# The token mixer's gate projection behind the S5 output product, v's first weight split between the last two S5 input tiles, y added behind one key tile, and the second FFN's first weight split behind the head norm

## The chip, the cores and the metric

The kernel runs as one program on the 8 NeuronCores of one Trainium2 chip. No core talks to another: each has its own tokens, and all read the same weights from memory. The metric is the device time in microseconds (us) of the slowest core. Each core has five engines that run beside one another and meet only at semaphores: TensorE (PE in the profile, its weight loads PEld), VectorE (DVE), ScalarE (ACT), GpSimd (POOL) and SyncE (SP), which here issues all DMAs, one after another in program order.

## The reference

One decoder layer (depth 1) with a prompt of 512 tokens and 8 sequences of 4 sampled tokens, width 1024, in float32:

```
h = modulate(rmsnorm(x, norm_ffn1), sh1, sc1)
x = x + 0.5 * g1 * swiglu(h, ffn1_w_in, ffn1_w_out)
h = modulate(rmsnorm(x, norm_mix), sh2, sc2)
u, q, k, v, g = jnp.split(h @ w_in_mix, IN_SPLITS, axis=-1)
y_s5, h_re, h_im = s5_scan(u, ...)                 # complex diagonal state, 32 groups of 64
y_s5 = jax.nn.gelu(y_s5)
glu_a, glu_b = jnp.split(y_s5 @ s5_w_glu, 2, axis=-1)
s5_out = glu_a * jax.nn.sigmoid(glu_b)
ret, s_new = retention_chunked(rotary(q), rotary(k) * RET_DK ** -0.5, v, s0)
ret_out = jax.nn.silu(g) * head_norm(ret)
x = x + g2 * (jnp.concatenate([s5_out, ret_out], axis=-1) @ w_out_mix)
h = modulate(rmsnorm(x, norm_ffn2), sh3, sc3)
x = x + 0.5 * g3 * swiglu(h, ffn2_w_in, ffn2_w_out)
```

and a last modulated RMS norm. sh, sc and g are products of a conditioning vector with `w_ada`.

## The kernel before

Each core answers for 80 tokens of its own (`OS`), but also carries the 432 tokens behind them through FFN1 and through the u, k and v projections, since the S5 state and the retention state sum over them. From q, g and the gate on, only the 80 tokens are worked on.

**Stages.** FFN1 and its residual end near 430 us of the profiled execution. The token mixer follows to near 560, FFN2 on the 80 tokens to 661, and the last norm to 670.

**Weights** come in chunks of 128 x 2048 floats (1 MB), numbered in the order of use. `place(c)` gives chunk c one of 11 buffers (`raw` 0 to 2, `late` 3 to 6, `late_eighth` 7, `more` 8 and 9, `c_slot` 10). SP walks the chunks in order (L422 to L431): `load_chunk(c)` waits until the last use of the chunk that had this buffer before is over, and then issues. A chunk whose buffer is still held so holds back all chunks behind it. For this change it matters that PG (the first chunk of g's weights) and OUT (the first of the output projection's four) share buffer `raw2`, so that SP waits for `own_ready` 2, which is raised at the end of g's projection, ahead of OUT; behind OUT in SP's order stand OUT+1, OUT+2, OUT+3 and all 33 chunks of FFN2 (UP2 + n in the code). OUT+1 waits for half of v's projection, OUT+2, OUT+3 and the first three chunks of FFN2 for its end, the fourth for `y_done`, and each later one for a product of the chunk that had its buffer.

**Splits.** A full product is made of three passes over float32r parts, hi*hi, hi*lo and lo*hi. ACT copies a weight chunk to its high part (`split_hi`, in FFN2 `split_late`), DVE subtracts for the low part (`split_lo`, `split_late`). q, g, the gate and the output projection read float32 chunks as they come, without splits.

**Order in the mixer.** It is written out by hand, engine by engine. PE (L1643 to L1763): u (`project_u`), k (`projection(PK, ...)`, with `past_sums` and `bu` of the S5 head between its tiles), own q, own g, v (96 matmuls of 128x512), S5 states' product y (L1666), key turn, gate `GLU` (L1685), retention state (L1691), scores, output `o`, new state, then `out_chunk(0)`, `turn_on`, `out_chunk(1..3)`, the norm's mean. v's tiles 0 and 1 overwrite the banks of the last S5 input tile: `clear` waits for `bu_read` 4, tiles 2 and 3 for 3. `hi_ready` and `lo_ready` guard each half of v's weights.

DVE (L1145 to L1302): S5 inputs (`past_products`, `turn_inputs(0..3)`), low part of v's first chunk, the scan (L1189), low part of its second chunk, the turn back of the states (L1198 to L1203, which raises `xo_ready`), key rotary, `rotate_k(0)` and `(1)`, y, `rotate_k(2)` and `(3)`, query rotary, then the retention head, with the low part of FFN2's first chunk (`split_late(0)`) ahead of the head norm.

ACT: high parts of v's chunks, q, silu of g (L723), the copies of v out of PSUM, gelu of y (L730), sigmoid (L733), and the high parts of FFN2's first three chunks.

Of the kernel before, what the change touches and what calls it, by code (L numbers as in the profile page):

```python
# [7 lines left out]
ALU, ACT = mybir.AluOpType, mybir.ActivationFunctionType  # L8
AX = mybir.AxisListType

P = 128
# [29 lines left out]
PU, PK, PQ, PV, PG = range(PROJ, PROJ + 10, 2)  # L41
# [71 lines left out]
def build(nc, a):  # L113

    with ExitStack() as ctx:
# [78 lines left out]
        _, b4 = overlay([("sq_", [P, 3, TOK], F32), ("b4", [P, 4, NT, 16], F32)])  # L194
# [35 lines left out]
        tok = [acc[i // 2][:, i % 2] for i in range(4)]  # L230
# [13 lines left out]
        def own4(ap):  # L244
            return ap[:, 0:HEADS * OS].rearrange("p (c n) -> p c n", c=HEADS)
# [265 lines left out]
        def _(act):  # L511
# [207 lines left out]


            act.wait_ge(own_ready, 2)
            act.wait_ge(scanned, 1)
            fn(g_o[:], own4(pn0), ACT.Silu).then_inc(g_ready, 1)  # L723

            act.wait_ge(tok_ready, 4)
            for t in range(4):
                copy(vt[:, t], tok[t]).then_inc(v_ready, 1)

            act.wait_ge(y_ready, 1)
            fn(y_o[:], y_o[:], ACT.Gelu_apprx_tanh).then_inc(gelu_ready, 1)  # L730
            act.wait_ge(late_done, 1)
            act.wait_ge(s_done, 1)
# [57 lines left out]
        def _(dve):  # L790
# [200 lines left out]
            def split_lo(c):  # L991
                at, n = 0, HT * P if c < PROJ and c % (HT + DT) >= HT else SLOT
                if c == PU + 1:
                    at = SLOT // 2
                dve.wait_ge(hi_ready, nth(c))
                tt(low(c)[:, at:n], buffer(c)[:, at:n], high(c)[:, at:n].bitcast(F32), ALU.subtract).then_inc(lo_ready, 1)  # L996
# [184 lines left out]
            c_mul(v_in, v_in, enter[:, 0], enter[:, 1], c8)  # L1181
            turn_inputs(2)
            turn_inputs(3)
            split_lo(PV)
            at_entry = z[:, :, :, 0:2 * GB:GB]
# [45 lines left out]
            rotary(k_o, swp_k, 1).then_inc(qd_ready, 1)  # L1231
            for t in range(2):
                rotate_k(t)
            st.step(tt(y_o[:], u_o[:], prmv("skip").unsqueeze(2).broadcast_to([P, CT, OS]), ALU.mult))
            dve.wait_ge(y_done, 1)
            tt(y_o[:], y_o[:], own4(pn1), ALU.add).then_inc(y_ready, 1)
            for t in range(2, 4):
                rotate_k(t)
# [43 lines left out]
            tt(mix[:, 0:CT], sig[:], own4(own_b), ALU.mult).then_inc(glu_ready, 1)  # L1282
            split_late(0)

# [12 lines left out]
            for h in range(HEADS):  # L1297
                ins = v.tensor_scalar(on[0:OS, h], tok[3][0:OS, DV * h:DV * (h + 1)], mv[0:OS, h, 0:1], hrstd[0:OS, h], ALU.subtract, ALU.mult)
            ins.then_inc(on_ready, 1)
            dve.wait_ge(onturn, 1)  # L1300
            dve.wait_ge(g_ready, 1)
# [59 lines left out]
        def _(pe):  # L1361
# [288 lines left out]
            own_projection(PQ, own_b)  # L1650
            pe.wait_ge(kt_ready, 3)
            own_projection(PG, pn0)

# [13 lines left out]
            ins.then_inc(y_done, 1)  # L1667


# [61 lines left out]
            def out_chunk(n):  # L1731
# [10 lines left out]
                ins.then_inc(late_done, 1)  # L1742

            def turn_rows(b):

                pe.wait_ge(rows_ready, b + 1)
                for m in range(4 * b, 4 * b + 4):
                    ins = nc.tensor.transpose((own_a, own_b)[b][:, OS * (m % 4):OS * (m % 4 + 1)], res_rows[0:OS, P * m:P * (m + 1)],
                                              ident[0:OS, 0:OS])
                ins.then_inc(rows_turned, 1)  # L1750
# [8 lines left out]

            out_chunk(0)  # L1760
            turn_on()
            for n in range(1, 4):
                out_chunk(n)  # L1763
            own_mean(0)
            for _ in range(6):

                mm(tok[3][:, 0:P], ident, ident, start=True, stop=True)

# [219 lines left out]
```

## Time and profile before

| | |
|---|---|
| time of the kernel | 679.11 us, median of 2 runs (675.13 to 683.10) |
| the profiled execution's own time | 672.37 us |
| its span on the slowest core (core 0) | 670.6 us |
| spans of the 8 cores | 665.7 to 670.6 us |
| PE busy | 626.5 us (93%) |
| DVE busy | 537.0 us (80%) |
| ACT busy | 250.8 us (37%) |
| mean rate of the DMA | 208 GB/s over the span |

Times below are microseconds from the start of the span of core 0. An engine's idle time before an instruction stands in square brackets behind it, with what ended it. The busy shares are means over stages with different limits: FFN1 is dense on PE, while the mixer is a chain of small steps that passes between PE, DVE, ACT and the DMA queue.

### The profile page before, as it was taken

To read this page: it belongs to the slowest core of one execution; us is meant where nothing else is said; L and a number is where in the kernel's file an instruction comes from. 1 tells how busy PE (TensorE), PEld (TensorE's weight loads), DVE (VectorE), ACT (ScalarE), POOL (GpSimd) and SP (SyncE) were. 2 spreads that over 40 slices of the span, in tenths; PEclk is the share of its full clock that TensorE was granted. 3 is DMA by queue.
4 is the path that set the end of the run, shared out by engine and by line. 5 is a ranking of instruction groups with operands and counts; after the bars stand their busy time and mean duration, and the time that the engine had idled before them with its cause. 6 is when DMAs were issued, how large, how long until landed. Compare 5 with 4: busy or idle time off the path is not lost.

```text
span 670.6 us, 9414 instructions; the slowest of 8 cores (665.7 to 670.6 us)
## 1 busy us (share of the span) xinstructions
PE 626.5 (93%) x3662; PEld 492.4 (73%) x3662; DVE 537.0 (80%) x819; ACT 250.8 (37%) x319; POOL 210.2 (31%) x278
## 2 busy tenths in 40 slices
PE   5798999999999999999999799999979878999995
PEld 4655888888887788887888688887768777566663
DVE  0555998999699999999998747557799448999983
ACT  2634234313211122231312443674050252777762
POOL 0000003999999999997000000160000000000000
PEclk9898999999999999999999999999979999999998
DMA  8994575678565657475565322302393499899950
GB/s 227 330 331 165 188 238 200 187 254 249 188 236 204 232 233 296 144 277 162 207 213 178 121 87 106 123 15 116 132 336 114 133 315 328 281 322 339 339 191 20
DMA packets 20924, 140.09 MB, mean 209 GB/s; under 512 B 2448, under 2 KB 2704, under 8 KB 5904
## 3 DMA queue, kind: packets, MB, share of 16 engines
q1 hardware_dynamic: 20880, 139.49, 61.4%
q8 instruction: 29, 0.48, 0.3%
q14 instruction: 15, 0.12, 0.1%
HBM read 138.58 MB, written 0.90 MB: 208 GB/s over the span
## 4 chain that ended last, share of the span: by engine, by line
PE 44%; DVE 33%; issue 10%; DMA 8%; ACT 4%; SPq 0%; DVEq 0%; POOLq 0%; POOL 0%; ACTq 0%
DVE pn L802 14%; PE acc L1572 8%; DVE wlo L996 7%; PE acc L1392 6%; PE acc L1785 5%; PE acc L1397 4%; DMA raw<-in_down 3%; PE pn L1785 3%; PE acc L1788 3%; DMA x<-in_x 3%; PE acc L1411 2%; PE pn L1572 2%; DMA c_slot<-in_proj 2%; DVE hid L1039 2%; PE acc L1517 2%
## 5 line engine op out<-in xcount | busy, mean ns | idle before, releaser
L802 DVE SCALAR_TENSOR_TENSOR pn<-ada,c_row 128x1024 f32<-128x1024 f32 x144 | 182.8, 1269 | 3.3
L1392 PE MATMUL acc<-hl,whi 128*128 128x512 f32 x608 | 148.7, 397 | 1.0 <-ACT whi L516 1.0
L1392 PEld LDWEIGHTS acc<-hl,whi 128*128 128x128 f32 x608 | 114.5, 188 | 29.2 <-ACT whi L516 1.4
L516 ACT ACTIVATE whi<-raw 128x2048 fp32r<-128x2048 f32 (+2 forms) x46 | 77.3, 1683 | 57.2 <-DMA raw<-in_down 38.9
L996 DVE TENSOR_TENSOR wlo<-raw,whi 128x2048 fp32r<-128x2048 f32 (+2 forms) x40 | 81.2, 2029 | 9.3 <-ACT whi L516 8.6
L1397 PE MATMUL acc<-hl,wlo 128*128 128x512 f32 x320 | 81.6, 397 | 1.2 <-DVE wlo L996 1.2
L1392 PE MATMUL acc<-hid,whi 128*128 128x512 f32 x308 | 74.5, 397 | 0.7 <-ACT whi L516 0.7
L516 ACT ACTIVATE hid<-h 128x512 fp32r<-128x512 f32 x22 | 13.9, 633 | 160.2 <-DVE h L1035 160.2
L1397 PEld LDWEIGHTS acc<-hl,wlo 128*128 128x128 f32 x320 | 60.2, 188 | 16.2 <-DVE wlo L996 1.6
L1392 PEld LDWEIGHTS acc<-hid,whi 128*128 128x128 f32 x308 | 58.0, 188 | 15.1 <-ACT whi L516 1.1
L497 POOL TENSOR_TENSOR hl<-h,hl 128x256 fp32r<-128x256 f32 (+1 forms) x16 | 12.6, 788 | 124.1 <-ACT hl L516 123.8
L1572 PE MATMUL acc<-whi,hl 128*128 128x512 f32 x128 | 40.4, 397 | 0.0
L1397 PE MATMUL acc<-hid,wlo 128*128 128x512 f32 x154 | 39.4, 404 | 0.0
L482 POOL MEMSET epsm<- 128x4 f32 x1 | 0.1, 102 | 110.8 <-ACT s5pow L641 110.8
L1397 PEld LDWEIGHTS acc<-hid,wlo 128*128 128x128 f32 x154 | 29.3, 193 | 6.8
L506 POOL TENSOR_TENSOR hrstd<-mv,epsm 80x4 f32<-80x4 f32 x1 | 0.2, 200 | 97.2 <-DVE mv L1290 97.2
L478 POOL TENSOR_TENSOR et<-u_o,k_o 128x4 f32<-128x4 f32 (+6 forms) x28 | 28.5, 1019 | 2.2
L474 POOL TENSOR_TENSOR u_o<-et,s5pow 128x4 f32<-128x4 f32 (+6 forms) x28 | 27.5, 983 | 2.3 <-POOL s5pow L465 0.2
L1572 PEld LDWEIGHTS acc<-whi,hl 128*128 128x128 f32 x128 | 23.9, 188 | 5.8
L479 POOL TENSOR_TENSOR et<-q_o,swp 128x4 f32<-128x4 f32 (+6 forms) x28 | 26.5, 946 | 0.0
L476 POOL TENSOR_TENSOR q_o<-et,s5pow 128x4 f32<-128x4 f32 (+6 forms) x28 | 23.4, 836 | 0.0
L1450 PE MATMUL acc<-prm 128*128 128x128 f32 x86 | 15.2, 335 | 7.2 <-ACT c_pad L572 4.2
(378 smaller groups left out, 1082.9 us busy)
## 6 DMA issues: line engine op xcount, KB each, us to landing
ada<-in_ada SPq DMA_DIRECT2D x36, 1024.0 KB, 6.1
raw<-in_up SPq DMA_DIRECT2D x28, 1024.0 KB, 9.3
raw<-in_down SPq DMA_DIRECT2D x16, 704.0 KB, 7.3
late<-in_up SPq DMA_DIRECT2D x10, 1024.0 KB, 11.8
ada_pe<-in_ada_pe SPq DMA_DIRECT2D x8, 1024.0 KB, 28.7
raw<-in_proj SPq DMA_DIRECT2D x7, 1024.0 KB, 4.9
late<-in_down SPq DMA_DIRECT2D x5, 1024.0 KB, 14.2
more<-in_up SPq DMA_DIRECT2D x4, 1024.0 KB, 10.9
```

The source lines that it names most:

```text
L474: st.mark(tt(rr, er, qr, ALU.mult))
L476: st.mark(tt(ri, er, qi, ALU.mult))
L478: st.mark(tt(et[:, 0, s, n:2 * n], rr, ii, ALU.subtract))
L479: st.step(tt(et[:, 1, s, n:2 * n], ri, ir, ALU.add))
L516: return fn(out, in_, ACT.Copy, scale=scale)
L802: ins = stt(out=junk, in0=ada[i % 2][:, k], scalar=1.0, in1=c_row[:, c], op0=ALU.mult, op1=ALU.mult, accum_out=mod[:, ADA_DVE[2 * i + k], ...
L996: tt(low(c)[:, at:n], buffer(c)[:, at:n], high(c)[:, at:n].bitcast(F32), ALU.subtract).then_inc(lo_ready, 1)
L1392: mm(bank(n), w_of(high(c), t), rhs[:, t, part], start=(t == 0 and part == 0), stop=False)
L1397: ins = mm(bank(n), w_of(low(c), t), rhs[:, t, 0], start=False, stop=(t == tiles - 1))
L1572: ins = mm(to, hl[:, k, part, P * t:P * (t + 1)], w, start=(k == 0 and n == 0), stop=(k == DT - 1 and n == 2))
L1785: mm(to[0:OS], x_hl[:, part], whi_late[n % 4][:, at:at + 512], start=first and part == 0, stop=False)
L1788: ins = mm(to[0:OS], x_hl[:, 0], low(c)[:, at:at + 512], start=False, stop=last)
```

## The change

On PE the own projection of g moves from ahead of v's projection to behind the S5 states' product, and its wait for `kt_ready` 3 goes (the product waits for 4). On ACT silu of g moves behind gelu of y; the wait for `scanned` goes to v's copies. On DVE three things move: the low part of v's first chunk ahead of the last `turn_inputs`, the sum of y ahead of `rotate_k(1)`, and FFN2's `split_late(0)` behind the head norm. On PE `out_chunk(1)` moves ahead of `turn_on`, and three small matmuls whose result nobody reads come before `own_mean(0)` (six stood behind it already).

```diff
@@ ACT @@
-            act.wait_ge(own_ready, 2)
+            act.wait_ge(tok_ready, 4)
             act.wait_ge(scanned, 1)
-            fn(g_o[:], own4(pn0), ACT.Silu).then_inc(g_ready, 1)
-            act.wait_ge(tok_ready, 4)
             for t in range(4):
                 copy(vt[:, t], tok[t]).then_inc(v_ready, 1)
 
             act.wait_ge(y_ready, 1)
             fn(y_o[:], y_o[:], ACT.Gelu_apprx_tanh).then_inc(gelu_ready, 1)
+            act.wait_ge(own_ready, 2)
+            fn(g_o[:], own4(pn0), ACT.Silu).then_inc(g_ready, 1)
@@ DVE @@
             turn_inputs(2)
+            split_lo(PV)
             turn_inputs(3)
-            split_lo(PV)
@@
-            for t in range(2):
-                rotate_k(t)
+            rotate_k(0)
             st.step(tt(y_o[:], u_o[:], ...skip..., ALU.mult))
             dve.wait_ge(y_done, 1)
             tt(y_o[:], y_o[:], own4(pn1), ALU.add).then_inc(y_ready, 1)
-            for t in range(2, 4):
+            for t in range(1, 4):
                 rotate_k(t)
@@
             tt(mix[:, 0:CT], sig[:], own4(own_b), ALU.mult).then_inc(glu_ready, 1)
-            split_late(0)
@@
             ins.then_inc(on_ready, 1)
+            split_late(0)
             dve.wait_ge(onturn, 1)
@@ PE @@
             own_projection(PQ, own_b)
-            pe.wait_ge(kt_ready, 3)
-            own_projection(PG, pn0)
@@
             ins.then_inc(y_done, 1)
+            own_projection(PG, pn0)
@@
-            out_chunk(0)
+            for n in range(2):
+                out_chunk(n)
             turn_on()
-            for n in range(1, 4):
+            for n in range(2, 4):
                 out_chunk(n)
+            keep_own_clock(3)
             own_mean(0)
-            for _ in range(6):
-                mm(tok[3][:, 0:P], ident, ident, start=True, stop=True)
+            keep_own_clock(6)
```

Three places show what this does to the engines' queues. The first is PE around v's projection. `acc<-nf,raw` is own q, `pn<-nf,raw` and `pn<-nf,c_slot` are own g, `acc<-whi,hl` begins v, `pn<-z,lc` is the S5 states' product, `acc<-prm,k_o` the key turn. Before:

```order
L1640 MATMUL acc<-nf,raw 64x80 x55
L1640 MATMUL pn<-nf,raw 64x80 [waits raw_in2,kt_ready]
L1640 MATMUL pn<-nf,raw 64x80 x7
L1640 MATMUL pn<-nf,c_slot 64x80 [waits raw_in10]
L1640 MATMUL pn<-nf,c_slot 64x80 x7
```

```order
L1640 MATMUL pn<-nf,c_slot 64x80 x8
L1572 MATMUL acc<-whi,hl 128x512 [waits bu_read,lo_ready,hi_ready]
L1572 MATMUL acc<-whi,hl 128x512
L1572 MATMUL acc<-more_lo,hl 128x512
L1572 MATMUL acc<-whi,hl 128x512 [waits bu_read]
```

and now:

```order
L1637 MATMUL acc<-nf,raw 64x80 x55
L1569 MATMUL acc<-whi,hl 128x512 [waits bu_read,lo_ready,hi_ready]
L1569 MATMUL acc<-whi,hl 128x512
L1569 MATMUL acc<-more_lo,hl 128x512
L1569 MATMUL acc<-whi,hl 128x512 [waits bu_read]
```

```order
L1661 MATMUL pn<-z,lc 32x80 x7
L1637 MATMUL pn<-nf,raw 64x80 [waits raw_in2]
L1637 MATMUL pn<-nf,raw 64x80 x7
L1637 MATMUL pn<-nf,c_slot 64x80 [waits raw_in10]
L1637 MATMUL pn<-nf,c_slot 64x80 x7
```

All of g's projection, with its two waits for weights, has left the place between q and v, where v's first matmul now stands; it is met again between the S5 states' product and the key turn.

The second is DVE ahead of the scan (L1189, now L1187). `more_lo<-more,whi` is the low part of a chunk of v, `prod<-acc,et` the four products of a `turn_inputs`, the fourth of which raises `bu_read`. Before:

```order
L1143 TENSOR_TENSOR z<-prod 128x320
L1136 TENSOR_TENSOR prod<-acc,et 128x320 [waits bu_done,dve_step]
L1137 TENSOR_TENSOR prod<-acc,et 128x320
L1138 TENSOR_TENSOR prod<-acc,et 128x320
L1139 TENSOR_TENSOR prod<-acc,et 128x320
L1142 TENSOR_TENSOR z<-prod 128x320 [waits dve_step,bu_read]
L1143 TENSOR_TENSOR z<-prod 128x320
L996 TENSOR_TENSOR more_lo<-more,whi 128x2048 [waits hi_ready,dve_step]
L1186 TENSOR_TENSOR z<-z,v_in 128x32x2
```

and now:

```order
L1141 TENSOR_TENSOR z<-prod 128x320
L994 TENSOR_TENSOR more_lo<-more,whi 128x2048 [waits hi_ready,dve_step]
L1134 TENSOR_TENSOR prod<-acc,et 128x320 [waits bu_done]
L1135 TENSOR_TENSOR prod<-acc,et 128x320
L1136 TENSOR_TENSOR prod<-acc,et 128x320
L1137 TENSOR_TENSOR prod<-acc,et 128x320
L1140 TENSOR_TENSOR z<-prod 128x320 [waits dve_step,bu_read]
L1141 TENSOR_TENSOR z<-prod 128x320
L1184 TENSOR_TENSOR z<-z,v_in 128x32x2 [waits dve_step]
```

The low part has gone ahead of the last tile's six operations; what precedes the scan is the same work in all.

The third is DVE at the head norm. `mix<-sig,acc` is the gated S5 output, `late_lo<-late,whi_c` the low part of FFN2's first chunk, `stat`, `mv` and `on` the norm, `mix<-g_o,acc` the gated retention output. Before:

```order
L1282 TENSOR_TENSOR mix<-sig,acc 128x320 [waits late_done,sig_ready]
L1268 TENSOR_TENSOR late_lo<-late,whi_c 128x2048 [waits hi2_ready]
L1287 BN_STATS stat<-acc 80x6 [waits o_done]
L1290 BN_AGGR mv<-stat 80x2 [waits dve_step]
L1298 TENSOR_SCALAR on<-acc,mv,hrstd 80x128 [waits dve_step,mv_ready,hrstd_ready]
L1302 TENSOR_TENSOR mix<-g_o,acc 128x320 [waits g_ready,onturn]
```

and now:

```order
L1279 TENSOR_TENSOR mix<-sig,acc 128x320 [waits late_done,sig_ready]
L1283 BN_STATS stat<-acc 80x6 [waits o_done]
L1286 BN_AGGR mv<-stat 80x2 [waits dve_step]
L1294 TENSOR_SCALAR on<-acc,mv,hrstd 80x128 [waits dve_step,mv_ready,hrstd_ready]
L1265 TENSOR_TENSOR late_lo<-late,whi_c 128x2048 [waits hi2_ready]
L1299 TENSOR_TENSOR mix<-g_o,acc 128x320 [waits g_ready,onturn]
```

The low part, which waits for ACT's high part and so for the chunk itself, now stands between the head norm and the retention output instead of ahead of both. SP's list of DMAs is the same before and now.

## Rows read from the trace of the kernel before

**Rows 1.** Chain of waits: start, length in us, what
```profile
504.87 22.50 PE acc L1572 x96
527.39 2.06 ACT vt L516 x4
...
535.87 2.29 issue
```

**Rows 2.** Timeline of PE: start, us, engine, line, op, tiles, form, count [idle <-ended by]
```profile
488.47 4.65 PE L1640 MATMUL acc<-nf,raw 128*64 128x80 f32 x128
496.42 1.34 PE L1640 MATMUL pn<-nf,raw 128*64 128x80 f32 x16 [3.29 <-DMA raw<-in_proj]
499.00 1.34 PE L1640 MATMUL pn<-nf,c_slot 128*64 128x80 f32 x16 [1.25 <-DMA c_slot<-in_proj]
...
527.29 1.39 PE L1666 MATMUL pn<-z,lc 128*32 128x80 f32 x64
529.51 0.64 PE L1673 MATMUL acc<-prm,k_o 128*80 128x128 f32 x4 [0.84 <-ACT vt L516]
531.29 4.57 PE L1685 MATMUL acc<-y_o,raw 128*64 128x80 f32 x125 [1.15 <-ACT y_o L730]
...
548.10 2.44 PE L1728 MATMUL acc<-mix,raw 128*64 128x80 f32 x64
...
657.23 0.62 PE L1788 MATMUL acc<-late_lo,hid_o 128*80 128x512 f32 x2
```

**Rows 3.** Window of 3.3 us: busy us of the engines, PEclk, DMA share, GB/s
```profile
499.00:502.30 3.30, 3.30 (x50) 3.30 (x52) 3.15 (x2) 0.46 (x1) 0.00 (x0) 0.50 0.99 385
```

**Rows 4.** Timeline of DVE
```profile
501.85 2.29 DVE L996 TENSOR_TENSOR more_lo<-more,whi 128x2048 fp32r<-128x2048 f32 x1
...
512.87 0.83 DVE L1203 TENSOR_TENSOR z<-z,rot 128x640 f32<-128x640 f32 x1
...
552.80 0.49 DVE L1302 TENSOR_TENSOR mix<-g_o,acc 128x320 f32<-128x320 f32 x1 [0.59 <-PE acc L1722]
...
555.24 0.56 DVE L1255 TENSOR_TENSOR gs<-acc,mod 128x32 f32<-128x32 f32 x2 [0.96 <-PE acc L1728]
```

**Rows 5.** Timeline of ACT
```profile
489.15 1.94 ACT L516 ACTIVATE whi<-more 128x2048 fp32r<-128x2048 f32 x1
...
529.48 1.28 ACT L730 ACT_TABLE_LOAD   x1
...
649.93 1.92 ACT L516 ACTIVATE whi_c<-late 128x2048 fp32r<-128x2048 f32 x1 [1.12 <-PE acc L1788]
```

**Rows 6.** Timeline of SP, each row from a window of its own: DMA issues
```profile
504.92 0.33 SPq L398 DMA_DIRECT2D raw<-in_out  x1
516.24 0.33 SPq L398 DMA_DIRECT2D more<-in_out  x1
527.39 0.33 SPq L398 DMA_DIRECT2D more<-in_out  x1
538.54 0.33 SPq L398 DMA_DIRECT2D raw<-in_up  x1
572.75 0.33 SPq L398 DMA_DIRECT2D late<-in_up  x1
632.85 0.33 SPq L398 DMA_DIRECT2D late<-in_down  x1
```

**Rows 7.** DMA view: KB and us to landing of [rows 6]'s issues, without the second
```profile
raw<-in_out SPq DMA_DIRECT2D x1, 1024.0 KB, 4.8
more<-in_out SPq DMA_DIRECT2D x1, 1024.0 KB, 7.1
raw<-in_up SPq DMA_DIRECT2D x1, 1024.0 KB, 20.2
late<-in_up SPq DMA_DIRECT2D x1, 1024.0 KB, 6.8
late<-in_down SPq DMA_DIRECT2D x1, 1024.0 KB, 14.1
```

More of the change, by code:

```diff
@@ L1742, in out_chunk, with keep_own_clock @@
                 ins.then_inc(late_done, 1)
+            def keep_own_clock(n):
+                for _ in range(n):
+                    mm(tok[3][:, 0:P], ident, ident, start=True, stop=True)
             def turn_rows(b):
```

## The prediction

> **What bounds the kernel now.** I read the page first: PE is busy 93% of the span, but that is a mean over stages, and the change touches the mixer alone. So the chain of waits comes next, for the stretch of the mixer. There the reader is to see that PE's dense work is the chain until own q ends, and that it then passes to a DMA: g's weights. The timeline of PE gives the sizes. Own q runs from 488.47 for 4.65 us, to 493.12 [rows 2]. Then PE stands still for 3.29 us until g's first chunk has landed and for 1.25 us until the second has [rows 2]. A window over what follows shows the granted clock at 0.50, the lower of its two levels (1.2 of 2.4 GHz), with PE busy all through [rows 3]: 16 matmuls of g take up to 1.34 us [rows 2], while own q's 128 of the same form took 4.65 us, or 0.58 for 16. v begins at 504.87 and takes 22.50 us [rows 1]. From q's end to v's start 11.75 us pass: 4.54 idle, 4.65 that g costs at the full clock, and 2.6 that the low clock adds.
>
> Behind v the mixer is a chain with short waits on PE: 0.84 us for v's copies, 1.15 for gelu [rows 2], an "issue" gap of 2.29 us inside the gate product [rows 1] for which the profile names no releaser. FFN2 comes last. There ACT's high part of the last chunk starts at 649.93, when PE gives a buffer free [rows 5], not when a transfer lands: PE sets the pace. The views of SP and DMA say how close the transfers are behind it, which matters below.
>
> **The change part by part.** *g out of the way, and v's low part ahead of the last S5 tile.* v's first matmul needs own q's end (493.12), the high part of its first chunk (489.15 + 1.94 = 491.1 [rows 5]) and the low part. DVE now comes to that before the last `turn_inputs`; it waits some 0.3 us for the high part, takes 2.29 us [rows 4] and is done near 493.5. v's first two tiles take 1.4 us (22.50 / 32 tiles each), and tile 0 then needs the fourth product of the last `turn_inputs`. Before, these six operations filled the 2.6 us ahead of the low part; the fourth ends 1.7 us after the first starts, at 495.2, so PE waits 0.3 more. v thus starts in effect at 493.8 and ends at 516.3, 11.05 us sooner. Its second half needs the low part of the second chunk, which ended at 501.85 + 2.29 = 504.1 [rows 4] and now 0.35 later, at 504.5; PE is there at 493.8 + 11.25 = 505.05. The cover is 0.5 us; without it each microsecond of lateness costs one.
>
> *g behind the S5 states' product.* The product needs DVE's turned states, at 512.87 + 0.83 + 0.35 = 514.05 [rows 4]; PE comes at 516.3, so no wait. 1.39 us later g starts, its weights long there, at full clock: 4.65 us by own q's row, to 522.3. The key turn (0.64) waits for v's copies no more (516.3 + 2.06 [rows 1] = 518.4), and the gate product finds gelu done: one key tile and the skip product fit before y arrives at 517.7, so y is added by 518.9, and the table load (1.28 [rows 5]) and gelu (0.5) end at 520.3. The gate product starts at 522.9 instead of 531.29: 8.4 us sooner. In one line: 11.75 removed, less 0.7 of new waits, less 4.65 for g in its new place, plus 1.99 of waits that g's work now hides. ACT's silu of g follows gelu at 522.3 to 522.8, with its own table load hidden behind PE's g, and is wanted only by the new state's product 15 us later.
>
> *y ahead of `rotate_k(1)`.* DVE then has three key tiles of 2.3 us behind y, done at 525.7, ahead of the gate product's end at 527.5 or later. It costs nothing; without the edit y would be added some 2 us later, which g's 4.65 us would hide as well.
>
> *The head norm ahead of FFN2's low part, and `out_chunk(1)` ahead of `turn_on`.* The first output chunk starts at 548.10 - 8.4 = 539.7 and the two take 2.44 and 2.33 us, to 544.5. The turn takes 0.5, and the retention output comes at 545.1 instead of 552.80 [rows 4], 7.7 sooner. Right behind it DVE waited 0.96 us for the second output chunk [rows 4]; that chunk is now there. From here to FFN2's first matmul DVE works without a break, so FFN2 starts 8.65 us sooner.
>
> *Three small matmuls ahead of the mean.* Some 0.4 us, by half of what six of their form cost at the same place; PE waits there over a microsecond for ACT's squares. Nothing.
>
> **The queue that g is moved past.** SP issues in order. OUT shares g's buffer, so it goes from 504.92 [rows 6] to g's new end, 522.3, and holds back OUT+1 (516.24) and the rest. Before, SP had sent two chunks by the time the long run began at 527.39; now eight go at once from 522.3: 5.1 us sooner, two chunks more. The first lands 4.8 us on [rows 7], at 527.1, in time for `out_chunk(0)` at 539.7. The pace after that has two rows. From the landing of OUT+2 (527.39 + 7.1 = 534.5) to that of the chunk issued at 538.54 (+ 20.2 = 558.7) there are 7 chunks: 3.46 us each. From 572.75 + 6.8 = 579.55 to 632.85 + 14.1 = 646.95 there are 21 chunks and half a megabyte of state: 3.13 us each [rows 6, 7]. PE eats one in about 2.85 us, so the queue falls behind in either case and what counts is its head start.
>
> The first chunk of FFN2 lands at 527.1 + 4 x 3.46 = 540.9; high part 1.9, low part 2.3, and DVE is free for the retention output at 545.1, just when PE's turn arrives. The last chunk lands 36.5 chunks behind OUT: 641.3 at the fast pace, 653.4 at the slow one. It may be late by what the last low part has in hand now: it ends near 649.93 + 1.92 + 2.29 = 654.1, and PE's first pass over it starts at 657.23 [rows 2], 3.1 later. So the last landing may be 653.0 before, and 653.0 - 8.65 = 644.4 now. I take 3.2 us, nearer to the long stretch of 67 us, which most resembles what is to come: 643.9, in time by 0.5. I put 0.25 us on both close calls: 8.4 us in all.
>
> The Trainium skill, DMA: Bandwidth & Descriptors, Specifications, gives each core some 358 GB/s of memory when its neighbour streams too. By that a chunk would take an estimated 2.9 us, the last would land near 634, and the stream would never be felt; the sum would be 8.65 instead of 8.4. The rows' 3.13 us are 335 GB/s, below the page's figure.
>
> **The sum.** Against the profiled execution's own time, 672.37 - 8.4 = 664.0. That execution was quicker than both timed runs (675.13 and 683.10); the three have a mean of 676.9, and the measured median of another kernel should fall about there, less the gain: 668.5. A measurement of this kernel can tell about 2%, 13 us, from no change.
>
> **Rivals.** (a) *The stream binds.* At 3.33 us the last chunk lands at 648.6, 4.2 us late, and 4.4 are left: 672.5. For it speaks that the time to landing grew from 6.8 to 14.1 us [rows 7], so the queue was losing ground already. (b) *The other side:* the queue held at OUT makes the kernel slower. From 3.45 us a chunk on, (653.0 - 527.1) / 36.5, the last landing is later than the old deadline, and at 3.46 it is slower by 0.4: 677.3. Against it, that pace was seen over 7 chunks alone, with a store of many small packets among them. (c) *The issue gap goes too.* It falls in the gate product, which now runs just as the queue fills again; if its cause is traffic, it may vanish (2.29 us more) or double. Vanished, FFN2 starts 10.9 us sooner, and the last landing at 643.9 is 1.8 behind the new deadline of 642.1: 9.1 us gained, at the fast pace 10.9: 667. (d) *v's second half stalls.* The cover is 0.5 us on core 0; 2 us late would leave 6.4: 670.5. (e) *Nothing comes of it,* because another wait in the mixer takes it all; I find none with more than 2 us of unseen length: 676.9.
>
> **How the numbers follow.** My forecast 0.52, (a) 0.17, (b) 0.06, (c) 0.14, (d) 0.06, (e) 0.05. The likeliest's own range is 7 to 10 us of gain. The timed runs scatter 4 us about their median, and with it the range goes from 661 to 677, into (a), (c) and (d), and to the edge of (e); (b) is left out with the far scatter. Faster by over 2% needs the full gain and 5 us of luck: 0.13. Slower by over 2% needs (b) and more: 0.03. Within 2%: 0.84.
>
> **What would show each step.** In the changed kernel's profile v should start within 1 us of own q's end with no idle gap of over 0.5 us on PE before it, at clock 1.00, and end near 516; g should take about 4.65 us behind the states' product; the gate product should start near 523 without a wait for gelu; SP should issue OUT near 522 with seven more right behind; FFN2 should start near 557. If ACT's last high parts wait for DMA instead of PE, the stream binds, and (a) or (b) holds. A v that starts late, a g at half clock, or a retention output that waits for FFN2's first chunk would each make the sum wrong at its step.

## The result and the profile after

| | kernel before | changed kernel |
|---|---|---|
| median of the runs beside each other | 679.69 us (10 runs) | 669.66 us (11 runs) |
| ratio to before, 95% interval | | 0.9922 [0.9900, 0.9944] |
| profiled execution: own time; span | 672.37 us; 670.6 us (core 0) | 669.66 us; 667.9 us (core 5) |
| q's last product to the turn of the retention rows, mean of 8 cores (least to most) | 57.67 us (56.55 to 59.15) | 48.37 us (48.37 to 48.38) |
| that turn to FFN2's first product | 13.95 us (13.29 to 14.94) | 17.25 us (14.85 to 19.64) |
| FFN2's products | 95.37 us | 95.41 us |

The medians count some executions in which a die ran slower, and the ratio leaves them out; it is the ratio that counts. On the 674.5 us of the kernel before in the next comparison it is 5.3 us, 0.8%, with an interval of 3.8 to 6.7 us: a gain, but less than the 8.4 us that were forecast. The last three lines of the table are worked out from the timeline of PE of each core. They say it in short: the mixer up to the turn became 9.3 us shorter, the stretch from there to FFN2 3.3 us longer, and FFN2 stayed as it was. What is left is 6.0 us by the profile, in line with the ratio. The profiled executions' own times are only 2.7 us apart, since the slowest core of the changed kernel ended own q 2.4 us later than the slowest one before (495.56 and 493.12), ahead of everything that moved on PE.

The slowest core in the view of the cores (the others have 660.0 to 666.7 us), and the page's row of busy times:

```profile
core 5: 667.9 us, clock 0.976
```

```profile
PE 629.5 (94%) x3668; PEld 495.7 (74%) x3668; DVE 537.1 (80%) x819; ACT 251.2 (38%) x319; POOL 210.2 (31%) x278
```

PE's share is hardly other than before. The timeline of PE, core 5, answers to [rows 2]:

```profile
490.91 4.65 PE L1637 MATMUL acc<-nf,raw 128*64 128x80 f32 x128
496.01 0.70 PE L1569 MATMUL acc<-whi,hl 128*128 128x512 f32 x2 [0.46 <-issue]
...
519.97 0.78 PE L1637 MATMUL pn<-nf,raw 128*64 128x80 f32 x16
...
524.55 0.64 PE L1668 MATMUL acc<-prm,k_o 128*80 128x128 f32 x4
525.11 4.65 PE L1680 MATMUL acc<-y_o,raw 128*64 128x80 f32 x128
...
543.92 0.50 PE L1717 MATMUL acc<-prm,on 80*128 80x80 f32 x4
551.47 3.77 PE L1723 MATMUL acc<-mix,more 128*64 128x80 f32 x64 [7.04 <-DVE mix L1299]
555.07 2.38 PE L1723 MATMUL acc<-mix,late 128*64 128x80 f32 x64
...
562.76 2.37 PE L1785 MATMUL acc<-whi_c,nf_hl 128*80 128x512 f32 x8 [1.29 <-DVE nf_hl L1332]
```

The first five rows are what the change is made for: v follows own q by 0.46 us, g's sixteen matmuls take 0.72 to 0.78 us in place of 1.34, and the gate product comes behind the key turn with no wait, and in one piece of 4.65 us, without the issue gap of [rows 1]. Then PE turns the retention rows at 543.92 and stands for 7.04 us, for the retention output on VectorE. That wait stands on all eight cores, from 2.78 to 7.04 us long. In the kernel before (core 0), PE waited ahead of the turn instead, for the head norm, and the low part that stands ahead of that norm had waited 1.31 us:

```profile
552.27 0.49 PE L1722 MATMUL acc<-prm,on 80*128 80x80 f32 x4 [1.74 <-DVE on L1298]
```

```profile
545.92 2.29 DVE L1268 TENSOR_TENSOR late_lo<-late,whi_c 128x2048 fp32r<-128x2048 f32 x1 [1.31 <-ACT whi_c L516]
```

The timeline of DVE in the changed kernel, to be read against [rows 4], says what VectorE does while PE stands:

```profile
540.40 1.36 DVE L1294 TENSOR_SCALAR on<-acc,mv,hrstd 80x128 f32<-80x128 f32 x4 [1.43 <-POOL hrstd L507]
548.72 2.29 DVE L1265 TENSOR_TENSOR late_lo<-late,whi_c 128x2048 fp32r<-128x2048 f32 x1 [6.96 <-ACT whi_c L516]
550.93 0.48 DVE L1299 TENSOR_TENSOR mix<-g_o,acc 128x320 f32<-128x320 f32 x1
```

Between the head norm and the retention output stands FFN2's first low part, and it waits 6.96 us. It waits for ACT, and ACT for a landing. The timeline of ACT, against [rows 5], with the last high parts too:

```profile
546.78 1.91 ACT L516 ACTIVATE whi_c<-late 128x2048 fp32r<-128x2048 f32 x1 [11.44 <-DMA late<-in_up]
...
633.88 1.92 ACT L516 ACTIVATE whi_v<-more 128x2048 fp32r<-128x2048 f32 x1 [1.43 <-DMA more<-in_down]
...
647.83 1.92 ACT L516 ACTIVATE whi_c<-late 128x2048 fp32r<-128x2048 f32 x1 [0.55 <-DMA late<-in_down]
```

And the chain of waits, against [rows 1], has it whole: PE's dense work to g's end, then SP's queue, one transfer of 18.87 us, ACT, and the output chunks:

```profile
496.01 22.71 PE acc L1569 x96
...
520.04 4.60 PE pn L1637 x128
...
526.05 1.74 SPq L398
527.89 18.87 DMA late<-in_up
546.78 1.92 ACT whi_c L516
...
551.47 5.98 PE acc L1723 x128
```

The timeline of SP, in [rows 6]' place, shows the burst: OUT goes when g has given its buffer free (PE's g ends at 524.62), and the rest of the queue right behind.

```profile
524.66 0.33 SPq L398 DMA_DIRECT2D raw<-in_out  x1
525.03 0.90 SPq L398 DMA_DIRECT2D more<-in_out  x2
526.05 1.74 SPq L398 DMA_DIRECT2D late<-in_out  x1
527.89 1.52 SPq L398 DMA_DIRECT2D late<-in_up  x3
```

The DMA view gives the times to landing, in [rows 7]' place, of OUT (issued at 524.66), of FFN2's first chunk (527.89) and of the last one (630.09):

```profile
raw<-in_out SPq DMA_DIRECT2D x1, 1024.0 KB, 6.6
...
late<-in_up SPq DMA_DIRECT2D x1, 1024.0 KB, 18.9
...
late<-in_down SPq DMA_DIRECT2D x1, 1024.0 KB, 17.7
```

So OUT lands at 531.28, FFN2's first chunk, four behind it, at 546.76, and the last at 647.80.

### The profile page after: what moved, and what is told of

Its sections match the earlier page's. It is cut to its first block, busy times and chain, and to the rows that moved or that the text cites. A ratio compares the mean times of both kernels' runs of the same rounds, so it can differ in the third digit from the quotient of the medians.

```text
span 667.9 us, 9424 instructions; the slowest of 8 cores (660.0 to 667.9 us)
## 1 busy us (share of the span) xinstructions
PE 629.5 (94%) x3668; PEld 495.7 (74%) x3668; DVE 537.1 (80%) x819; ACT 251.2 (38%) x319; POOL 210.2 (31%) x278
## 4 chain that ended last, share of the span: by engine, by line
PE 46%; DVE 32%; issue 11%; DMA 8%; ACT 3%; SPq 1%; DVEq 0%; ACTq 0%
DVE pn L800 15%; PE acc L1569 8%; DVE wlo L994 7%; PE acc L1389 6%; PE acc L1785 5%; PE acc L1394 4%; DMA x<-in_x 3%; DMA late<-in_up 3%; PE pn L1785 3%; PE acc L1788 3%; DMA raw<-in_down 2%; PE acc L1408 2%; PE pn L1569 2%; DVE hid L1037 2%; PE acc L1514 2%
## 5 line engine op out<-in xcount | busy, mean ns | idle before, releaser
L478 POOL TENSOR_TENSOR et<-u_o,k_o 128x4 f32<-128x4 f32 (+6 forms) x28 | 30.1, 1075 | 2.2
L479 POOL TENSOR_TENSOR et<-q_o,swp 128x4 f32<-128x4 f32 (+6 forms) x28 | 25.1, 898 | 0.0
L474 POOL TENSOR_TENSOR u_o<-et,s5pow 128x4 f32<-128x4 f32 (+6 forms) x28 | 24.3, 870 | 2.3 <-POOL s5pow L465 0.2
L1447 PE MATMUL acc<-prm 128*128 128x128 f32 x86 | 17.2, 369 | 7.5 <-ACT c_pad L572 4.4
```

The lines of the kernel that those rows point to most:

```text
L474: st.mark(tt(rr, er, qr, ALU.mult))
L478: st.mark(tt(et[:, 0, s, n:2 * n], rr, ii, ALU.subtract))
L479: st.step(tt(et[:, 1, s, n:2 * n], ri, ir, ALU.add))
```

## The experiments

The landing theory (L in some of the expectations) is: VectorE's queue is in order, the low part in front of the retention output waits for a late landing, and this takes some 3 us of the gain and hides what more there would be. Against it stand rivals: that the end of the weight stream sets the time and not its start (T), and that earlier transfers cost time elsewhere (C). A theory beside them (I) says that the issue gap on PE comes and goes with the traffic. Each kernel was timed against the kernel before on the same chip. Where a line says "q to turn" and the like, it is the mean of the eight cores as in the table above.

**The g part alone.** The changed kernel with its end part as before:

```diff
             tt(mix[:, 0:CT], sig[:], own4(own_b), ALU.mult).then_inc(glu_ready, 1)
+            split_late(0)
 ...
             ins.then_inc(on_ready, 1)
-            split_late(0)
 ...
-            for n in range(2):
-                out_chunk(n)
+            out_chunk(0)
             turn_on()
-            for n in range(2, 4):
+            for n in range(1, 4):
                 out_chunk(n)
```

> The changed kernel without its last part: FFN2's first low part stands ahead of the head norm again, out_chunk(1) behind the turn. Theory L (landing): in the changed kernel DVE stands still 6.96 us in front of FFN2's first low part, because the first FFN2 chunk lands at 546.8 on core 5, and everything from there is fixed to that landing. Then the head norm (4.2 us), the turn (0.6) and out_chunk(1)'s residual come behind the landing too: the kernel loses 4 to 5 us against the changed one and is about as fast as before, 0 to 1.5 us faster. Rival T (tail): the end of the weight stream sets the time, not the start; then the place of the low part is without effect, and it is 5 us faster than before like the changed kernel.

Measured: 675.72 us, ratio 1.0015 [0.9998, 1.0031]: no gain at all, if anything 1 us lost, where theory L had a gain of 0 to 1.5 us and rival T one of 5. DVE and PE of its slowest core, core 6 (a row of each timeline):

```profile
546.69 2.29 DVE L1265 TENSOR_TENSOR late_lo<-late,whi_c 128x2048 fp32r<-128x2048 f32 x1 [12.52 <-ACT whi_c L516]
```

```profile
553.04 0.80 PE L1717 MATMUL acc<-prm,on 80*128 80x80 f32 x4 [12.96 <-DVE on L1295]
```

With the low part ahead of the head norm, the whole head norm waits for the landing, and PE's turn 12.96 us for it (9.2 to 13.0 over the cores). Everything that g's move won on PE is gone again: q to turn is 57.52 us, where it was 57.67 before.

**The end part alone,** on the kernel before: the low part behind the head norm and two output chunks ahead of the turn.

> The kernel before with the last part alone: the low part behind the head norm and two output chunks ahead of the turn. Theory L: here the FFN2 chunk lands at 542.1, ahead of the head norm, so nothing waits on it; only the 0.96 us gap of DVE and part of the 1.74 us wait of PE go: 0.3 to 1.5 us faster than before. Rival G (g's move gains less than forecast): the end part would carry the gain by itself, 3 us or more.

Measured: 672.22 us, ratio 0.9965 [0.9947, 0.9982], 2.4 us gained; turn to FFN2 is 12.62 us in place of 13.95. That is 0.9 us above the most that was expected, but the interval goes from 1.2 to 3.6 us, and from q to FFN2's end the cores' means differ by 1.2 us (165.8 and 167.0). The two parts are not a sum: -1.0 and +2.4 make 1.4, together they give 5.3. The end part is above all what lets g's part through.

**v's first low part back behind the last S5 tile,** in the changed kernel:

```diff
             turn_inputs(2)
-            split_lo(PV)
             turn_inputs(3)
+            split_lo(PV)
```

> The changed kernel with the low part of v's first chunk behind the last S5 input tile again. The prediction's sum: v starts 2.3 to 2.6 us later, PE idle for as long, the gate product 2 us later. Theory L: g ends 2 us later too, so the held queue, the first landing of FFN2 and all behind it come 2 us later: 2 us slower than the changed kernel, some 3 us faster than before. Rival T: the start of v is covered by later waits (7 us idle of DVE), so nothing changes: 5 us faster than before.

Measured: 671.71 us, ratio 0.9969 [0.9955, 0.9983], some 3.2 us slower than the changed kernel. Its PE and DVE, core 6:

```profile
498.51 0.71 PE L1569 MATMUL acc<-whi,hl 128*128 128x512 f32 x2 [2.81 <-issue]
```

```profile
496.12 2.29 DVE L994 TENSOR_TENSOR more_lo<-more,whi 128x2048 fp32r<-128x2048 f32 x1
```

The low part ends at 498.41 and v starts 0.1 us later, so the 2.81 us that the row puts down to "issue" are a wait for it. q to turn grows by 3.7 us: 2.4 at v's start (2.81 in place of 0.46), and v itself takes 24.1 us in place of 22.7, since its first matmuls run at a low granted clock behind the wait (0.65 from 498.5 to 503.4, where the changed kernel has 1.00). Some of it comes back in the wait for the landing: the turn comes 3.7 us later, FFN2 2.9. Theory L, with 2 us, had no term for the clock.

**The kernel before with its weights held back:** SP waits for gelu ahead of OUT+2, and with it everything that SP issues later. Nothing else is changed.

> The kernel before with one more wait on SP: the third output chunk and all behind it are issued only when gelu of y is done, some 3.5 us later than now. Theory I (instruction fetch): the issue gap in the gate product (0.5 to 2.3 us on four cores of eight) is a fetch of TensorE's instructions behind weight packets; with the queue empty until 531 it goes on all cores. The weights land 3.5 us later in return; the first FFN2 chunk near 545.6, so the low part ahead of the head norm waits: in all 0 to 3 us slower than before. Rival: the gap belongs to the gate product itself and stays.

Measured: 678.81 us, ratio 1.0080 [1.0062, 1.0098], 5.4 us slower, and so outside the 0 to 3 us that were expected. PE, core 4, and a view by windows of the stretch up to 532 (us, busy time of PE, PEld, DVE, ACT and POOL, granted clock, DMA share, GB/s):

```profile
533.71 4.65 PE L1687 MATMUL acc<-y_o,raw 128*64 128x80 f32 x128 [1.15 <-ACT y_o L732]
...
555.66 0.80 PE L1724 MATMUL acc<-prm,on 80*128 80x80 f32 x4 [5.29 <-DVE on L1300]
```

```profile
520.00:532.00 12.00, 11.16 (x108) 8.82 (x107) 2.78 (x9) 2.17 (x5) 0.00 (x0) 1.00 0.21 82
```

In the kernel before, the issue gap stood on four of the eight cores (0, 2, 4 and 7), 0.48 to 2.29 us long. Here it is gone on all eight: 4.65 us in one piece, as in the changed kernel. In both, the queue was quiet when the product began. And a queue held at OUT+2, with nothing won ahead of it, costs time, since the turn waits for the same low part: 2.9 to 6.4 us over the cores, where it waited 1.74. From q to FFN2's end this makes 2.9 us in the cores' mean and 4.1 on the slowest core (171.9 for 167.8); the rest of the 5.4 is not accounted for. That is the price that rival (b) was about, by another mechanism than the end of the stream.

**FFN2's first low part behind the residual's sums,** in the changed kernel:

```diff
             ins.then_inc(on_ready, 1)
-            split_late(0)
 ...
             residual(G2, tok, GROUPS[0], ((late_done, OUT + 3 - GLU), (out_done, 1), (late_done, OUT + 4 - GLU)))
+            split_late(0)
```

> The changed kernel with FFN2's first low part moved once more, behind the three residual sums of the output projection. Theory L: DVE no longer waits for the landing ahead of the retention output; PE's idle 7 us before the third output chunk go. But ACT stands in front of the same landings (chunks 1 to 3 of FFN2, the third at 552.0) before it can take the squares, so only some 2 us more are gained than by the changed kernel: 7 us faster than before. Rival T: no gain over the changed kernel, 5 us faster than before, with ACT's last high parts waiting longer for DMA.

Measured: 667.87 us, ratio 0.9894 [0.9869, 0.9920]. The interval overlaps that of the changed kernel, and its profile says why the two are close. PE and ACT of core 0:

```profile
543.78 1.60 PE L1723 MATMUL acc<-mix,more 128*64 128x80 f32 x39 [0.58 <-DVE mix L1298]
...
554.64 3.71 PE L1757 MATMUL pn<-nt_o,prm 128*128 128x80 f32 x16 [4.72 <-ACT nt_o L759]
```

```profile
550.81 1.91 ACT L516 ACTIVATE whi<-late 128x2048 fp32r<-128x2048 f32 x1 [1.35 <-DMA late<-in_up]
552.73 1.28 ACT L746 ACT_TABLE_LOAD   x1
```

The wait of 7 us ahead of the output chunk has shrunk to 0.58, so it was the low part's. But PE now waits 4.72 us for the norm's squares: ACT's queue is in order too, and in it three high parts, each waiting for a landing, stand ahead of the table load and the squares. Turn to FFN2 is 17.54 us, no less than the changed kernel's 17.25. The stall had moved to the next engine, as theory L had it.

**ACT's queue mended as well:** besides, the squares and the root ahead of the high parts 1 to 3.

```diff
-            for n in range(3):
-                split_late(n)
+            split_late(0)
 ...
             own_root(0)
-            split_late(3)
+            for n in range(1, 4):
+                split_late(n)
```

> The changed kernel with FFN2's first low part behind the residual sums on VectorE (as split_behind_sums) and, besides, the head norm's squares and root on ScalarE ahead of the high parts 1 to 3. In split_behind_sums ScalarE stood at 544 to 551 us for the landings of those weights, ahead of the head norm's root, and FFN2 began at 561.02 on core 0, with the end 95.4 us behind. If these landings set FFN2's start: FFN2 starts 1.5 to 3 us sooner, and the time is 1.5 to 3 us under split_behind_sums, ratio 0.985 to 0.988 to the kernel before; the last landing (some 8 us ahead of the end there) doesn't bind. If the root wasn't what FFN2 waits for: the high parts come later and PE waits for them, ratio 0.989 to 0.994.

Measured: 668.08 us, ratio 0.9912 [0.9883, 0.9940], an interval too wide to tell from the last one. The 0.985 to 0.988 that were expected did not come. It was run again, beside the changed kernel on one chip:

> The changed kernel once more, beside the version with the roots first, on one chip. In the traces the mean over the cores from q's last product to FFN2's last is 167.0 us before and 161.0 us in the changed kernel, 161.3 with the low part behind the sums and 159.2 with the roots first too. Expected here: ratio 0.990 to 0.9945 to the kernel before, and from the turn to FFN2's start 14 to 20 us, different from core to core, since a landing ends it.

> The version with the low part behind the sums and the roots ahead of the high parts 1 to 3, once more. If the traces tell the order of the versions: 1 to 2.5 us under the changed kernel of the same call, from the turn to FFN2's start 13.7 us on each core, and then on some cores a wait of 2 to 3 us in FFN2 for the weights' high parts near 620 us, since the stream of weights is what binds next. If the order by the ratios so far is right: within 1 us of the changed kernel.

Measured: the changed kernel 668.16 us, ratio 0.9914 [0.9888, 0.9940]; this one 665.60 us, ratio 0.9885 [0.9856, 0.9914]. It is 2.6 us under the changed kernel by the medians, and the fastest of all that were run. The two intervals overlap, but five of its six executions (664.75 to 666.17) are under all six of the changed kernel (667.43 to 668.84), and one is above (669.22). Turn to FFN2 is now 13.7 us on each of the eight cores, in both runs: no landing is left in that stretch. Its PE, ACT and DVE, core 1 of the second run:

```profile
554.43 1.90 PE L1785 MATMUL acc<-whi_c,nf_hl 128*80 128x512 f32 x6 [2.64 <-ACT whi L516]
...
620.62 1.08 PE L1788 MATMUL acc<-late_lo,hid_o 128*80 128x512 f32 x4
623.87 0.36 PE L1774 MATMUL acc<-prm,res_rows 80*128 80x80 f32 x2 [2.17 <-DVE res_rows L1346]
```

```profile
616.39 1.92 ACT L516 ACTIVATE whi_v<-late_eighth 128x2048 fp32r<-128x2048 f32 x1 [1.15 <-DMA late_eighth<-in_down]
...
619.24 1.92 ACT L516 ACTIVATE whi_c<-raw 128x2048 fp32r<-128x2048 f32 x1 [0.73 <-DMA raw<-in_down]
```

```profile
621.19 2.29 DVE L1265 TENSOR_TENSOR wlo<-raw,whi_c 128x2048 fp32r<-128x2048 f32 x1 [0.32 <-ACT whi_c L516]
623.40 0.41 DVE L1346 TENSOR_TENSOR res_rows<-res_rows,pn 80x256 f32<-80x256 f32 x1
```

FFN2 starts 3.5 us sooner than in the changed kernel, and gives 1.6 to 2.2 of them back: its products take 97.1 and 97.6 us in the two runs in place of 95.4. Near 620 us the product that gates the hidden rows (`res_rows` in the view) stands on DVE behind a weight's low part, that behind ACT's high part, and that behind a landing. Here the stream of weights binds at last, as in rival (a), but in the middle of FFN2 and not at its last chunk. What was expected of the first run, that the landings don't bind, looked at the last one alone.

**OUT's loads earlier.** Two kernels give OUT's chunks other buffers, so that the queue isn't held by g. In the first, OUT itself goes at 506.63 (core 0) and the rest from 517.78, ahead of g:

```diff
-        mid_places = (2, 0, 1, 2, 0, 1, 8, 9, 2, 10) + (0, 1) + (2, 8, 9, 3)
-        late_places = (4, 5, 6, 7, 0, 1, 2, 8, 9, 3)
+        mid_places = (2, 0, 1, 2, 0, 1, 8, 9, 2, 10) + (0, 1) + (8, 9, 3, 4)
+        late_places = (5, 6, 7, 2, 0, 1, 8, 9, 3, 4)
```

> The changed kernel with other buffers: the four output chunks take buffers 8, 9, 3, 4 instead of 2, 8, 9, 3, and FFN2's chunks 5, 6, 7, 2, 0, 1, 8, 9, 3, 4 in turn, so that no load behind the gate's needs g's projection to be over until FFN2's fourth. Theory L: SP issues OUT near 507 and five more near 517 to 518 instead of eight at 524 to 529; FFN2's first chunk lands near 534 to 537 instead of 546.8, DVE and ACT wait for none, the mixer keeps the 10 us that it has gained up to the turn: 10 to 12 us faster than before. Rival T: the stream's end is only 6 us earlier and binds; 7 us faster. Rival C (contention): the landings do not come sooner in proportion, because the weights' pace falls with more in flight; 5 to 6 us faster.

Measured: 668.28 us, ratio 0.9905 [0.9882, 0.9928]. PE, core 0:

```profile
523.57 0.42 PE L1668 MATMUL acc<-prm,k_o 128*80 128x128 f32 x2
526.45 0.58 PE L1668 MATMUL acc<-prm,k_o 128*80 128x128 f32 x2 [2.47 <-issue]
526.97 5.81 PE L1680 MATMUL acc<-y_o,raw 128*64 128x80 f32 x126
533.57 0.35 PE L1680 MATMUL acc<-y_o,raw 128*64 128x80 f32 x2 [0.79 <-issue]
```

Turn to FFN2 falls by 4.9 us, to 12.37 on each core, so the landing was all that stood there. But q to turn grows by 5.1, from 48.37 to 53.44: PE stands between two matmuls of one group, with no releaser named, and the key turn and the gate product are the places. The gaps are 3.4 of the 5.1 in the cores' mean. The matmuls behind them run at a low granted clock (0.79 from 526.9 to 533.0 on core 0, where 126 of the gate product take 5.81 us and all 128 took 4.65). The time of 6.4 us under the kernel before is near the 5 to 6 of rival C, but not by its mechanism, which had the landings late. In the second (OUT and OUT+1 early, buffers 8, 9, 2, 3) the other six chunks go behind g:

> The changed kernel with other buffers: output chunks in 8, 9, 2, 3 instead of 2, 8, 9, 3 (FFN2's 4, 5, 6, 7, 0, 1, 8, 9, 2, 3). Two output chunks so go near 507 and 518, and only the other six are held until g's projection is over, near 524. Theory L and I: the first FFN2 chunk is third and not fifth in that run and lands near 536 to 538 instead of 545 to 547, so DVE does not wait; and the instructions that TensorE needs next are still fetched while little else moves, so that the issue gaps of out_first (0.8 to 2.8 us at the key turn, 0.8 to 2.7 in the gate product) stay away or under 0.5 us: FFN2 starts 10 us sooner than before, 9.5 to 12 us faster than before. Rival C: the issue gaps of out_first came from something else in the new buffers and come back: 6 us faster.

Measured: 669.43 us, ratio 0.9934 [0.9918, 0.9951]. Turn to FFN2 is 12.37 us again and q to turn 52.48; the gaps stand in the gate product on seven of eight cores, up to 2.7 us. They came back, as in rival C, and the gain is 4.4 us and not the 9.5 to 12 of theories L and I; that something in the new buffers makes them is not shown. That second kernel with both queues mended as above:

> out_two_early, with FFN2's first low part on DVE behind the residual sums, and on ACT the squares and the root ahead of the high parts of FFN2's chunks 1 to 3. Theory L: with two chunks loaded early, neither engine waits for a landing there any more, so it only takes the low part's 2.3 us out of DVE's queue: 0 to 1 us more than out_two_early, about 11 us faster than before. If landings still bind in out_two_early: 2 to 4 us more than it.

Measured: 669.95 us, ratio 0.9946 [0.9932, 0.9961], q to turn 53.55 us, turn to FFN2 13.71, 3.6 us faster than before where some 11 were expected. With the landing out of the way already, the other order of ACT wins nothing, and its FFN2 starts 1.3 us later than in the kernel without it. Loading earlier, three times over, took the landing's wait away and paid about as much in issue gaps and the low clock behind them.

**y behind two key tiles,** in the changed kernel:

> The changed kernel with y behind two tiles of k in place of one. Every theory: the gate product g starts only at GLU, after all of k, so y and the tiles of k are the same PE work in another order: within 0.5 us of the changed kernel, ratio 0.991 to 0.994 to the kernel before. If y's sums on VectorE or the state's transfers wait for y's place: 0.5 to 1.2 us slower than the changed kernel.

Measured: ratio 0.9923 [0.9884, 0.9963] with q to turn at 48.38 us: the edit to y is worth nothing, as all theories had it.

## Why the prediction was off, point by point

The time of 669.66 us lies in the range of 661 to 677 and 1.2 us from the 668.5 that were named, and "within 2%" was the likeliest class. The gain was to be 8.4 us, 7 to 10, and is 5.3. That the time came so near is luck: 668.5 was taken from a mean of 676.9 us over three executions of the kernel before, of which one had 683.10, and that kernel takes 674.5 in the next comparison. A base 2.4 us too high and a gain 3.1 us too large nearly cancel. Against the 664.0 that was named for the profiled execution, its 669.66 is 5.7 us more.

- **g out of the way: right.** v follows own q with no gap above 0.46 us, at clock 1.00, and takes 22.7 us. The wait of DVE for the high part, foretold as 0.3 us, is 0.33. The cover of v's second half held: no second wait. The edit's part was forecast as 2.6 us of DVE work that no longer stands ahead of the low part; undone it costs 2.4 us at v's start. With v's late start the clock falls too, which the forecast had no term for (1.4 us in v). Windows by clock, core 5, against [rows 3]:

```profile
499.00:502.30 3.30, 3.30 (x15) 2.65 (x15) 3.30 (x2) 0.00 (x0) 0.00 (x0) 1.00 0.92 320
...
547.00:600.00 53.00, 46.03 (x322) 32.41 (x323) 49.38 (x67) 35.99 (x33) 0.00 (x0) 0.94 0.99 331
600.00:647.00 47.00, 47.00 (x214) 30.37 (x213) 40.46 (x30) 34.20 (x29) 0.00 (x0) 1.00 0.98 339
551.50:555.20 3.70, 3.70 (x68) 3.70 (x70) 3.53 (x9) 3.18 (x2) 0.00 (x0) 0.62 0.97 343
```

- **g behind the states' product, y, gelu: right.** 4.65 us at full clock, no wait ahead of the gate product.
- **Rival (c), chance 0.14, came true:** the issue gap went. The turn was to come 51.4 us behind own q's end (544.5 less 493.12) and comes 48.4 behind it, 3.0 sooner: 2.3 are the gap, and 0.7 are the gate product's start, its length and the output chunks, 0.2 to 0.3 each. By itself this is gain, and it sharpened what follows. It is a reading of core 0: four cores of the kernel before had no such gap to lose, and the mean over the cores is 0.65 us.
- **The step that failed** is the one on FFN2's first low part: "high part 1.9, low part 2.3, and DVE is free for the retention output at 545.1, just when PE's turn arrives", with 0.25 us for both close calls (the other one is the end of the stream). The landing was put at 18.6 us behind g's end (540.9 less 522.3) and came, on core 5, 22.1 behind it (546.76 less 524.62). Of the 3.5 us, 1.8 are the first landing, 6.6 us in place of 4.8, which was taken from a chunk that went out alone [rows 7]; now seven more went with it. The rest is the pace of the next four chunks: (546.76 - 531.28) / 4 = 3.87 us, where 3.46 was taken as the slow end. 3.5 us of late landing and 3.0 of early turn, on top of the 0.58 that the turn's return takes in any case, make the 7.04. A term that was put at 0.25 at most, by a balance of two estimates, was 6.5. Over the eight cores the landing came 17.9 to 22.1 us behind g's end, so that on cores 1, 4 and 7 it was no later than forecast, and still PE waited 2.8 to 3.4 us: there it is the early turn alone. In the cores' mean the landing takes 4.9 us of the gain (17.25 us from turn to FFN2, and 12.37 in the kernels in which nothing there waits for one, which is what the forecast comes to). The mechanism was seen, and the last part of the prediction names it as something to look for, but it had no chance and no price of its own.
- **What the stall costs beyond itself:** PE stood 7 us, and the output chunk behind it took 3.77 us at a granted clock of 0.62 (last window above), where the next took 2.38.
- **The stream's end: right.** From the first landing to the last are 116.5 us over 36.5 chunks, 3.19 each; 3.2 was taken. The last lands at 647.80, 10.4 us ahead of FFN2's end at 658.15, while the least over the cores of the two kernels with the roots first is 8.07. The sign that was named for (a), ACT's last high parts waiting for DMA, did appear (633.88 above), and yet FFN2 took its 95.4 us. The sign was too weak; the low part's wait on PE's side is the one to ask for.
- **The rate of the weights.** The prediction set the 358 GB/s that the Trainium skill (DMA: Bandwidth & Descriptors, Specifications) gives a core against rows at 335. The windows show 331 and 339 GB/s over a hundred microseconds, at a DMA share of 0.98 and more. The measurement decides, and the stream is felt indeed, in the kernel with the roots first.
- **Three small matmuls ahead of the mean, y:** nothing, as said. The end part alone is without those three, and turn to FFN2 takes 12.36 us there on core 0; with them it takes 12.37 in the kernel with OUT's loads early.

What stays open: why PE's issue gaps follow the weights' traffic. That they do is shown by the held kernel and by the three with early loads. The likely reason is that PE's instructions come through the same transfers; the DMA view of the changed kernel shows one packet on the queue for instructions while the weights' queue is empty, from 518 to 524.5:

```profile
q8 instruction: 1, 0.02, 1.0%
```

In the kernel before such a packet falls between 527 and 540, among 399 of the queue that carries the weights. The traces say more than that. On core 0 this packet starts at 535.73 and takes 0.96 us, PE stops at 535.87, and it goes on at 538.15, 1.5 us behind the packet's end. Over all cores of all fourteen traces there are 72 issue gaps of PE of more than 0.25 us from 515 to 546, and each ends 0.9 to 1.6 us behind the end of such a packet of 16 KB. They also stand at fixed places: in the kernel before always ahead of the 126th matmul of the gate product, and with early loads ahead of the 3rd of the key turn and the 127th of the gate product, 128 matmuls and as many weight loads apart; where one falls in the output product, it is ahead of the 168th matmul. That fits a wait for the next block of instructions, and it doesn't fit a wait for data. No run held that packet and nothing else, so the reason is strongly argued and not shown. Nor was a version tried that spaces SP's queue out.

## What to carry to other kernels

An operation that waits for a transfer is a gate in an in-order queue, so put it behind everything that is ready, on each engine: here VectorE and ScalarE had the same fault, and mending one alone moved the wait to the other. When a balance of two estimates is what makes a wait zero, give it a rival and a price of its own, and take the landing from a chunk that went out with as many others as it will have now. And before a load is made earlier, look at what PE does in that stretch: a transfer is not free beside short matmuls.

## What the hardware showed unexpectedly

- Gaps of 0.3 to 3.5 us between matmuls of one group, with no releaser, come and go with the weights' traffic: none in the gate product with the queue quiet at its start (all cores of the held and the changed kernel), up to 3.5 us with it full (the kernel with two chunks early and both queues mended). Each ends 0.9 to 1.6 us behind a 16 KB packet of the instruction queue. Early loads moved them and didn't remove them.
- Of a burst of eight transfers of 1 MB, the first landed 6.6 us after its issue on core 5, and 5.1 to 7.1 us after it on the other cores, where 4.8 was the row before; the next four came 3.87 us apart on core 5, and the 32 behind them about 3.1 us apart (101 us from 546.76 to 647.80, half a megabyte of state among them).
- After 7 us without a matmul PE ran on at a granted clock of 0.62 for 3.7 us, which is a mixture of its two levels (1.2 and 2.4 GHz); after 2.8 us without one it ran at 0.65 for 4.9 us.
